# Query weights of three more heads held in SBUF, and four experts weighed ahead of the third head's query

**Profile.** The page is one execution under the profiler, slowest core; times in us unless marked ns, Lnnn a source line. Parts: engine busy times, 40 slices in busy tenths (PEclk is TensorE's granted clock), DMA queues, the critical chain, the costliest instruction groups (busy, mean ns, idle before and its releaser), DMA issues.

```text
span 2288.7 us, 21585 instructions
## 1 busy us (share of the span) xinstructions
PE 2075.2 (91%) x6098; PEld 1096.6 (48%) x6098; DVE 1432.6 (63%) x3234; ACT 696.0 (30%) x1510; POOL 717.1 (31%) x627
## 2 busy tenths in 40 slices
PE   9999999999999999999887778899999988887876
PEld 8854464455867655444332222266544444232222
DVE  3989856665551346666667676532666666666674
ACT  1113102111200214344443434423334344433442
POOL 1253420000000014445554444300244555444442
PEclk9999999999999999999999999999999999999999
DMA  6445443444445259999999999962799999999997
GB/s 229 147 156 184 166 147 135 176 167 164 172 163 221 81 188 397 421 422 421 422 422 421 422 422 422 422 260 95 295 421 421 421 422 422 421 422 422 422 422 313
DMA packets 98441, 703.05 MB, mean 307 GB/s; under 512 B 11136, under 2 KB 11648, under 8 KB 13248
## 3 DMA queue, kind: packets, MB, share of 16 engines
q0 software_dynamic: 73856, 537.17, 56.5%
q1 hardware_dynamic: 20880, 147.33, 17.9%
q10 hardware_dynamic: 3632, 17.63, 2.0%
HBM read 700.51 MB, written 1.05 MB: 307 GB/s over the span
## 4 chain that ended last, share of the span: by engine, by line
PE 42%; DMA 32%; issue 5%; ACT 5%; DVE 3%; POOL 1%; POOLq 0%; DVEq 0%; ACTq 0%
DMA arena<-uv,expert_index 32%; PE aux L975 12%; PE acc L553 10%; PE acc L518 6%; PE aux L518 4%; PE aux L828 4%; PE acc L898 2%; PE acc L985 1%; ACT arena L1497 1%; ACT arena L1500 1%; ACT L1497 1%; ACT L1489 1%; DVE arena L2213 1%; POOL arena L1233 1%; PE acc L875 0%
## 5 line engine op out<-in xcount | busy, mean ns | idle before, releaser
L975 PE MATMUL aux<-arena 128*128 128x512 f32 x2048 | 1007.6, 620 | 185.5 <-ACT arena L1500 181.2
L1233 POOL DMA_INDIRECT arena<-uv,expert_index x512 | 603.7, 1179 | 987.5 <-PE aux L975 596.6
L2213 DVE SCALAR_TENSOR_TENSOR arena<-arena 128x1024 f32<-128x1024 f32 x512 | 633.5, 1237 | 426.4 <-DMA arena<-uv,expert_index 425.9
L975 PEld LDWEIGHTS aux<-arena 128*128 128x128 f32 x2048 | 366.7, 192 | 725.5 <-ACT arena L1500 439.0
L1497 ACT ACTIVATE arena<-ident,dots 128x128 f32<-128x128 f32 x512 | 205.2, 401 | 704.1 <-DVE arena L2213 701.8
L553 PE MATMUL acc<-x,w_ring 128*128 128x256 f32 x1264 | 279.4, 384 | 5.1 <-DVEq L1950 2.7
L553 PEld LDWEIGHTS acc<-x,w_ring 128*128 128x128 f32 x1264 | 243.3, 193 | 40.3 <-issue 3.3
L1500 ACT ACTIVATE arena<-arena,gate 128x128 f32<-128x128 f32 x512 | 205.4, 401 | 17.1
L1704 DVE TENSOR_TENSOR first_query_weights<-w_ring 128x1024 f32<-128x1024 f32 (+1 forms) x67 | 80.8, 1206 | 92.5 <-PE aux L518 81.8
L518 PE MATMUL acc<-first_query_weights,arena 128*128 128x512 f32 (+1 forms) x268 | 133.6, 580 | 0.1
L1746 DVE SCALAR_TENSOR_TENSOR arena<-arena,channel_vectors (+1 forms) x240 | 108.5, 530 | 0.2
(11 more groups left out here) (325 smaller groups left out, 1821.9 us busy)
## 6 DMA issues: line engine op xcount, KB each, us to landing
w_ring<-stream SPq DMA_DIRECT2D x139, 1024.0 KB, 4.8
arena<-uv,expert_index POOLq DMA_INDIRECT x512, 14.9
first_query_weights<-first_heads ACTq DMA_DIRECT2D x4, 1024.0 KB, 8.7
row_vectors<-rows ACTq DMA_DIRECT2D x3, 1024.0 KB, 12.1
scratch<-keys ACTq DMA_DIRECT2D x2, 1024.0 KB, 6.3
arena<-ret_out_held ACTq DMA_DIRECT2D x2, 1024.0 KB, 15.4
x<-first_heads ACTq DMA_DIRECT2D x2, 1024.0 KB, 4.8
arena<-rows ACTq DMA_DIRECT2D x1, 1024.0 KB, 4.8
```

The lines of the kernel that those rows point to most:

```text
L975: last = nc.tensor.matmul(AUX[2 * tt + c][:, :], DG[:, slot, :], G[:, row(slot), D + c * 512:D + (c + 1) * 512], start=False, stop=closes)
L1233: pool.indirect_dma_start(G[:, row(s), :], None, uv, bass.IndirectOffsetOnAxis(ap=EIDX[:, par, s:s + 1], axis=0),).then_inc(gathered[s % R ...
L2213: v.scalar_tensor_tensor(G[:, row(slot), 0:D], G[:, row(slot), 0:D], 1.0, HTM[:, tt, :], ALU.mult, ALU.mult, accum_out=HD[:, slot:slot + 1 ...
```

**Timings so far.**

- time, median of 3 runs: 2290.41 us (2289.93 to 2290.5)
- profiled execution: time / span: 2290.45 us / 2288.7 us
- TensorE matmul busy: 2075.2 us, 91%
- VectorE busy: 1432.6 us, 63%
- ScalarE busy: 696.0 us, 30%
- GpSimd busy: 717.1 us, 31%
- gathers (software queue): moved, share of 16 DMA engines: 537.17 MB, 56.5%
- weights and other loads (q1): moved, share: 147.33 MB, 17.9%
- chain of waits that ended last: TensorE / DMA / issue / ScalarE: 42% / 32% / 5% / 5%

**Task.**

```python
q = (xb @ w_q).reshape(PEER_TOKEN_BLOCK, PEER_HEADS, 2, PEER_HALF)
s = jnp.einsum('thcd,hckd->thck', q, sub_keys)
s1, i1 = lax.top_k(s[:, :, 0], PEER_TOPK)
s2, i2 = lax.top_k(s[:, :, 1], PEER_TOPK)
cand_s = s1[..., :, None] + s2[..., None, :]          # 16 x 16 pairs
top_s, pos = lax.top_k(cand_s (flat), PEER_TOPK)
gate = jax.nn.softmax(top_s, axis=-1)
h = gelu(einsum('thkd,td->thk', u[eidx], xb))
return jnp.einsum('thk,thkd->td', gate * h, v[eidx])
```

**Modification.**

- The query weights of the fourth to sixth head leave the stream (peer_q0 and peer_q1 have 2 blocks each, not 5). ScalarE loads them with three DMAs of 1 MB in each layer into SBUF of their own (RESIDENT_W): in the first layer after the retention heads are gated, in the second after the attention heads.
- The room comes from the turned queries: QT keeps one head, not eight. Other tiles (MIX1, PTT, OM and the scratch of the rotary and decay tables) move to other addresses.
- The first four slots are used (dot, weight, weigh_slot) before the third head's early query; the query steps and search pieces that stood beside them are doubled up in slots five to eight.
- Rows of the gather ring are given up singly: in the first layer gathers five and six wait for one named step of the projection each (rows_left), seven and eight for its end; in the second only gather seven waits for the projection's end, and gather eight for the norm of the second tile.
- The order of the rest of the first layer's projection changes to one column half after the other.

```diff
 EARLY = 3
+RESIDENT = 3
+FIRST = 4
 CARRIED = 10
...
           ("br_conv", 4), ("br_sgu", 4), ("w_out", 4), ("ffn_in", 22), ("ffn_out", 11), ("ple", 1),
-          ("ple_gate", 4), ("ret_qk", 8), ("ret_v", 8), ("ret_g", 8), ("ret_out", 6), ("peer_q0", 5),
-          ("mla_in_uq", 6), ("mla_k", 1), ("mla_v", 1), ("mla_out", 4), ("peer_q1", 5)]
+          ("ple_gate", 4), ("ret_qk", 8), ("ret_v", 8), ("ret_g", 8), ("ret_out", 6), ("peer_q0", HEADS - EARLY - RESIDENT),
+          ("mla_in_uq", 6), ("mla_k", 1), ("mla_v", 1), ("mla_out", 4), ("peer_q1", HEADS - EARLY - RESIDENT)]
 BLOCKS = sum(n for _, n in STREAM)
...
         PS = region(64, 2 * MLA_HEADS)
-        PTT = region(42, 8)
-        OM = region(56, MLA_HEADS)
+        PTT = region(92, 8)
+        OM = region(48, MLA_HEADS)
         KRM = region(86, 2)
...
         SCO = region(64, 2 * HEADS * TT, NKEYS)
-        QT = region(80, 16)
+        QT = region(80, 2)
+        RESIDENT_W = [region(at, TILES, P) for at in (72, 82, 90)]
         HTM = region(101, TT, D)
-        MIX1 = region(72, 2, D)
+        MIX1 = region(56, 2, D)
         DG = region(109, RING, P)
...
-        def row(s):
-            return (s + 2) % RING
+        def row(layer, s):
+            return s if layer else (2, 3, 4, 5, 7, 0, 1, 6)[s]
...
         waits_passed = sem("waits_passed")
+        rows_left = sem("rows_left")
+        resident_loaded = [sem(f"resident_loaded{j}") for j in range(RESIDENT)]
         keys_loaded = sem("keys_loaded")
...
                         last = nc.tensor.matmul(ring.bank()[:, at:at + NKEYS],
-                                                QT[:, 2 * head + c, tt * P:(tt + 1) * P],
+                                                QT[:, c, tt * P:(tt + 1) * P],
                                                 KEYS[:, 2 * head + c, :], start=True, stop=True)
...
                         q = c * kt + k - (kt if kt == 16 else 0)
-                        if q % 4 == 3 and 0 <= q < 15:
+                        if kt == 16 and (c, k) in ((1, 15), (0, 3)):
+                            last.then_inc(rows_left, 1)
+                        elif not rest:
+                            last.then_inc(projected, 1)
+                        elif q % 4 == 3 and 0 <= q < 15:
                             last.then_inc(w_free[(base + q // 4) % SLOTS], 1)
-                        if not rest:
-                            last.then_inc(projected, 1)
...
                     nc.tensor.matmul(AUX[c][:, :], ALPHA_I[:, :], HTM[:, 0, c * 512:(c + 1) * 512], start=True, stop=False)
+                for s in range(FIRST):
+                    weigh_slot(layer, 0, s, layer * (PEER_SLOTS + 1) + 1 + s + 1)
                 pe.wait_ge(third_loaded, 16 * (layer + 1))
...
-            def weigh_slot(tt, s, count, closes=False):
+            def weigh_slot(layer, tt, s, count, closes=False):
...
                     last = nc.tensor.matmul(AUX[2 * tt + c][:, :], DG[:, slot, :],
-                                            G[:, row(slot), D + c * 512:D + (c + 1) * 512], start=False, stop=closes)
+                                            G[:, row(layer, slot), D + c * 512:D + (c + 1) * 512], start=False, stop=closes)
                 last.then_inc(slot_free, 1)
-            def query_step(s):
+            def query_step(layer, u, s):
...
                     ring.wait_free()
-                w, slot = tile(None)
+                if u < RESIDENT:
+                    if s == 0:
+                        pe.wait_ge(resident_loaded[u], 16 * (layer + 1))
+                    w, slot = RESIDENT_W[u][:, s:s + 1, :], None
+                else:
+                    w, slot = tile(None)
                 k, half = s % KT, s // KT
...
                 for u in range(HEADS):
-                    for s in range(TOPK):
-                        weigh_slot(0, s, base + u * TOPK + s + 1, u == HEADS - 1 and s == TOPK - 1)
+                    for s in range(0 if u else FIRST, TOPK):
+                        weigh_slot(layer, 0, s, base + u * TOPK + s + 1, u == HEADS - 1 and s == TOPK - 1)
                         if 1 <= u <= HEADS - AHEAD and s == 2:
...
-                            for k in range(3) if u and s == 2 else () if u and s < 2 else (s,):
-                                query_step(k)
+                            two = 2 * (s - FIRST)
+                            for k in range(3) if u and s == 2 else () if u and s < 2 else \
+                                    (two, two + 1) if u == 0 and s < 2 * FIRST else (s,):
+                                query_step(layer, u, k)
                         else:
...
                     for s in range(TOPK):
-                        weigh_slot(1, s, base + HEADS * TOPK + s + 1 + i * TOPK)
+                        weigh_slot(layer, 1, s, base + HEADS * TOPK + s + 1 + i * TOPK)
                 for s in range(TOPK):
-                    weigh_slot(1, s, base + (UNITS - 1) * TOPK + s + 1, s == TOPK - 1)
+                    weigh_slot(layer, 1, s, base + (UNITS - 1) * TOPK + s + 1, s == TOPK - 1)
                     if layer == 0 and s in (3, 6):
...
             peer(0, YG, 16, out0, [(1, 0), (1, 1)],
-                 [(1, k) for k in range(2, 8)] + [(0, k) for k in range(8)] + [(1, k) for k in range(8, 16)])
+                 [(1, k) for k in range(2, 16)] + [(0, k) for k in range(8)])
             experts(0)
...
                             pool.wait_ge(slot_free, free0 + n + 1 + i * 2 * TOPK)
-                            if par == 0 and s == RING // 2:
+                            if par == 0 and layer == 0 and s in (4, 5):
+                                pool.wait_ge(rows_left, s - 3)
+                            if par == 0 and s == RING - 2:
                                 pool.wait_ge(projected, TT * (layer + 1))
+                            if par == 0 and layer and s == RING - 1:
+                                pool.wait_ge(tokens_ready, 8)
                             if s % 8 == 0:
...
                             pool.indirect_dma_start(
-                                G[:, row(s), :], None, uv,
+                                G[:, row(layer, s % RING), :], None, uv,
                                 bass.IndirectOffsetOnAxis(ap=EIDX[:, par, s:s + 1], axis=0),
...
+            def load_resident(layer, j):
+                act.dma_start(RESIDENT_W[j], first_heads[2 * EARLY + RESIDENT * layer + j]).then_inc(resident_loaded[j], 16)
             gain_heads(3)
+            for j in range(RESIDENT):
+                load_resident(0, j)
...
                 def store_queries(head):
-                    evacuate(ACT.Copy, QT[:, 2 * head:2 * head + 2, :])
+                    evacuate(ACT.Copy, QT[:, :, :])
...
                     ring.wait_full_alone()
-                    ring.release(nc.scalar.activation(QT[:, 2 * head:2 * head + 2, tt * P:(tt + 1) * P],
+                    ring.release(nc.scalar.activation(QT[:, :, tt * P:(tt + 1) * P],
                                                       ring.bank()[:, 0:2 * P].rearrange("p (c t) -> p c t", c=2), ACT.Copy))
...
                 exps(0, units0 + 1, None)
+                for s in range(FIRST):
+                    slot_weights(0, s, None)
                 root(RT)
...
                 for unit in range(HEADS):
-                    for s in range(TOPK):
+                    for s in range(0 if unit else FIRST, TOPK):
                         slot_weights(unit, s, None)
-                        if s == 0:
+                        if s == (0 if unit else FIRST):
                             exps(1 - unit % 2, units0 + unit + 2, None)
...
                     act.dma_start(MIX1, rows[5:7].partition_broadcast(P)).then_inc(rows_loaded, 16)
+                    load_resident(1, 0)
+            load_resident(1, 1)
+            load_resident(1, 2)
             peer(1)
...
                     dve.wait_ge(gathered[slot], landed if i is None else landed + i * 16 * (2 * TOPK // RING))
-                    v.scalar_tensor_tensor(G[:, row(slot), 0:D], G[:, row(slot), 0:D], 1.0, HTM[:, tt, :], ALU.mult, ALU.mult,
+                    v.scalar_tensor_tensor(G[:, row(layer, slot), 0:D], G[:, row(layer, slot), 0:D], 1.0, HTM[:, tt, :], ALU.mult, ALU.mult,
                                            accum_out=HD[:, slot:slot + 1]).then_inc(dots_ready, 1)
...
+                for s in range(FIRST):
+                    slot_dots(0, 0, s, None)
                 mixer_norm(1)
                 dve.wait_ge(tokens_ready, 4 * layer + 4)
-                with repeat(dve, HEADS // 2, (chain, 2 * PIECE_STEPS)) as i:
-                    for unit in range(2):
+                pieces = [(p, 1) for p in range(CARRIED, PIECES)] + [(p, 2) for p in range(CARRIED)]
+                for s in range(FIRST, TOPK):
+                    slot_dots(0, 0, s, None)
+                    for p, unit in pieces[2 * (s - FIRST):][:2] if s < 2 * FIRST else pieces[s:s + 1]:
+                        if (p, unit) == (0, 2):
```

(25 more changed lines are left out.)

**Forecast.** It took both expert stages to be bound by the DMA engines, full at 422 GB/s. Six blocks fewer (-14.9 us) and fuller starts (-3 us), about -17.5 us, gave 2273 us, range 2265 to 2284.

**Effect.** Change in run time: -0.18%.

| | before | after |
|---|---|---|
| time, median of 14 runs each | 2289.88 us (2287.99 to 2291.04) | 2285.76 us (2283.18 to 2288.92) |
| ratio after / before | | 0.9982 (95% interval 0.9974 to 0.9989) |
| profiled execution: time / span | 2290.45 / 2288.7 us | 2283.18 / 2281.5 us |
| gathers (q0): share of the 16 DMA engines | 56.5% | 56.8% |
| weights through the stream's queue (q1) | 147.33 MB | 141.04 MB |

The change makes the kernel faster by 4.1 us (0.18%), well short of the 17.5 us forecast. The 6.3 MB that left the stream's queue are there, and as much came to ScalarE's.

The account below looks back on a forecast made before the run.

Parts of the forecast that it names:

- What bounds the stages: Both expert stages, 903 to 1480 us and 1660 to 2260 us: DMA engines full at 422 GB/s, TensorE busy 85%.
- Six blocks are worth 14.9 us: Both expert stages: three 1024 KB stream blocks fewer in each, 2.49 us a block at 422 GB/s, save 14.9 us.
- Four early slots fill the hole and 3 us are gained: Stage starts: four rows freed some 10 us earlier, fifth slot about 7 us later; about a third of 9.6 us gained.
- the 868.6 us from which rows were to come free: First layer's start: the gather ring has no free rows until slots are weighed, near 868.6 us, though the projection ended at 853.64.
- The loads ahead cost nothing: The moved weight loads come ahead of the expert stages, in stretches bound by TensorE, and were expected to cost nothing.
- The other side: Early dots and weights delay second tile's norm and early queries; DMA dry 10 us or more per layer, about 2296; slower 0.05.

**Why the prediction was wrong.**

The forecast was 2273 us: 14.9 us from six weight blocks of 1 MB taken out of the two expert stages, and 3 us from fewer holes at their starts (together 17.9 us, which it rounded to about 17.5). Measured were 2285.76 us against 2289.88, 4.1 us faster. **The main cause: at the start of each stage the DMA engines ran dry while the gathers waited for rows of their ring, and the loss there grew from 7.6 to 9.9 us in the first layer and from 1.6 to 5.7 us in the second.** That is 6.4 us more where 3 us less was forecast, a miss of 9.4 us (by the first trace after) of the 13.4 us by which the medians missed the forecast saving. Of the other 4 us 0.7 us lie at the ends of the stages, and 3.1 us are what that trace, the fastest of its 14 runs, saved beyond the median.

- *What bounds the stages: right.* From 903 to 1480 us and from 1660 to 2260 us the DMA engines move 422 GB/s before and after the change.
- *Six blocks are worth 14.9 us: right for the bytes, not for the time.* The bytes moved in the two stages fell by about 3.1 MB each, 7.3 and 7.4 us at 422 GB/s. With the resident weights but without the early slots, the second stage kept 6.4 us of them and the first only 0.6 us, since there the blocks had filled a hole.
- *Four early slots fill the hole and 3 us are gained: this step failed.* It weighed the blocks taken away, the rows freed early and the later fifth slot against each other by feel, and took one answer for both layers. Its parts were good: the ninth gather came 9.4 us earlier (858.22 us, not 867.67) and the fifth slot 7.1 us later, against some 10 and about 7 us forecast. Only the 868.6 us from which rows were to come free was read one slot late (the first slot was weighed from 864.83 us on). What failed is the balance of the two, a gain where the loss grew.
  - In the first layer four gathers, 10 us of DMA, do start earlier, and the engines are full from 850 to 870 us. Then the thirteenth gather waits 10.37 us for the fifth slot, which the early slots themselves had put back by 6.9 us, with the blocks gone that could have filled the time: 241 GB/s from 870 to 880 us, where the kernel with the early slots and all blocks still in the stream moved 397. When 2.6 us of TensorE's work between the fourth and the fifth slot was left out, that start lost 7.2 us instead of 9.9 to 10.1. Without the early slots the hole is larger (145 GB/s from 860 to 870 us; 12.1 us lost), so there they earn 2 to 3 us.
  - In the second layer the early slots are a loss. Their dots wait on VectorE for gathers that have not landed, the norm of the second tile stands behind those dots, the eighth gather waits for that norm, and all gathers behind it wait in GpSimd's order: 13.55 us of waiting, and 39 to 184 GB/s for some 4 us. The prediction did not have this wait in its sum; it is new with the change, which put the norm's vectors into that gather's row (before, the eighth gather waited only for the projection's end). With the early slots kept in the first layer only, the wait was 5.51 us and the stage 651.6 us long, against 653.0 and 653.2 in two traces of the changed kernel. In the total (2284.07 us) this is within the spread of the runs.
- *The loads ahead cost nothing: wrong by about 2 us.* In the first layer they cause no wait that the trace shows. In the second, the last block of the output projection lands 9.0 us after its issue, not 4.8, and TensorE waits 1.5 to 2.3 us in all five traces with the loads, in none of the three without. With those loads cut to a sixteenth the kernel took 2282.52 us, 2.1 to 3.2 us less than with them, at the edge of what the spread of the runs lets one tell.
- *The other side, a delay that eats the saving: it was the right mechanism at the wrong price.* It was put at 10 us or more in each layer with a small chance; it came at 2.3 and 4.1 us. In the second layer the way was the one it named, through the dots and the second tile's norm. The early slots without the resident weights did turn out slower than before, 2294.20 us, ratio 1.0015 (1.0005 to 1.0024).
- *What is left open.* The last gather of the first stage took 15.8 us in all traces of kernels with the early slots or the resident weights, and 14.8 before; all of them also have the new order of the ring's rows, and no run tells which it is. Nor did a run give the eighth gather of the second stage a row that it need not wait for. And the time before the first gather (837.5 to 839.6 us) and the stretch between the stages (125.5 to 130.0 us) differ from trace to trace by as much as the whole gain, in part with the granted clock around 1500 us (1.00 to 0.66); that is why the stages, and not the totals, tell these kernels apart.

**What to carry to other kernels.**

Bytes taken out of a DMA-bound stage shorten it only while the DMA engines still have something to do: where buffers come free late, a prefetched block was filling a hole for nothing. Here three blocks less were worth 0.6 us in one stage and 6.4 us in the other. So list, for the start of such a stage, each transfer with the time from which it may be issued, and look for the one that waits longest; the transfers behind it in the same engine's order wait with it, as four gathers did here behind the eighth. Work pulled ahead of other work pays only where its data has landed by then: the same edit brought 2 to 3 us in one layer and cost about 2 us in the other.

**What the runs showed of the hardware.**

- TensorE's clock was granted at 0.66 on average from 1640 to 1650 us in the kernel with the early slots alone, so part of that stretch ran at the lower of its two levels (1.2 and 2.4 GHz). Ahead of it, from 1630 to 1640 us, TensorE had been busy for 7.24 of 10 us, with waits for gathers. Two early slots took 6.73 us there, and 3.70 us just before. In the second trace of the changed kernel TensorE was as idle in that place (7.22 of 10 us) and the clock stayed at 1.00, so one such stretch doesn't tell when it falls.
- In the kernel after, three changes of ScalarE's function (to gelu, to exp and back to gelu, 869.68 to 874.82 us) cost a table load of 1.28 us each; the change from gelu to a plain scaled copy cost none. The Trainium skill, "ScalarE: Activation LUTs", section "What ACT_TABLE_LOAD costs", gives about 1283 ns for the load and 1380 ns for a drain with it. The load agrees; of the drain this trace shows nothing, since each load begins 0.02 us behind the function before it and the next function begins 0.01 to 0.02 us behind the load, so the measured 1.28 us is what such a change costs here. The three stand between the early slots and the sixth slot, the first of them ahead of the fifth, on the chain that keeps the gathers waiting; before the change three stood ahead of the second slot in the same way.
